# Sums of squares for the layer and final norms taken in the load and PLE stages of a two-layer encoder trunk

**Profiler page.** One profiled execution on the slowest core, in us unless ns is written; L12 is line 12 of the kernel. 1 busy time (PEld: TensorE's weight loads), 2 busy tenths in 40 slices (PEclk: granted clock), 3 DMA queues, 4 the chain that ended last, 5 costly groups with the idle time before them and its releaser, 6 DMA issues.

```text
span 3240.5 us, 52027 instructions; the slowest of 8 cores (3209.4 to 3240.5 us)
## 1 busy us (share of the span) xinstructions
PE 2396.5 (74%) x16960; PEld 1348.8 (42%) x16960; DVE 1580.8 (49%) x3081; ACT 1325.0 (41%) x2141; POOL 207.0 (6%) x569
## 2 busy tenths in 40 slices
PE   2497755899598766699755977649986977558996
PEld 2343344454344345454443433435433433435444
DVE  4325554236725556227664345542475355542375
ACT  3312255653412247453432223657433223556433
POOL 1200000000200000100002000000002000000000
PEclk8598878899798779899856978789997988789997
DMA  4653232420434231620156522342204622333202
GB/s 115 128 108 67 82 99 61 121 33 8 62 97 77 72 115 31 157 34 7 45 183 114 117 57 85 90 112 61 37 4 77 118 62 80 96 84 93 37 4 111
DMA packets 261638, 254.44 MB, mean 79 GB/s; under 512 B 94464, under 2 KB 233728, under 8 KB 259584
## 3 DMA queue, kind: packets, MB, share of 16 engines
q1 hardware_dynamic: 175488, 198.68, 19.7%
q0 software_dynamic: 85888, 52.44, 13.1%
HBM read 208.90 MB, written 94.57 MB: 94 GB/s over the span
## 4 chain that ended last, share of the span: by engine, by line
PE 58%; DVE 13%; ACT 9%; DMA 8%; issue 7%; SPq 3%; POOL 1%; DVEq 1%; ACTq 0%; POOLq 0%
PE psa L258 56%; ACT sb_PT L229 4%; SPq L255 3%; PE psa L262 3%; DMA sb_qn<-qb 2%; DVE sb_PT L232 2%; ACT sb_sq L229 2%; DVE sb_f32a L232 2%; DMA sb_xs<-x 1%; DMA y<-sb_yst 1%; DVE sb_u L242 1%; DVE sb_hT L242 1%; DMA sb_qtB<-qTa 1%; DVE sb_hb L232 1%; DVE sb_on L232 1%
## 5 line engine op out<-in xcount | busy, mean ns | idle before, releaser
L258 PE MATMUL psa<-sb_hbf,sb_wg 128*128 128x512 bf16 x1664 | 385.2, 395 | 19.8 <-ACT sb_vbaug L229 19.8
L229 ACT ACTIVATE sb_PTb<-psa 128x512 bf16<-128x512 f32 (+3 forms) x640 | 305.8, 532 | 205.0 <-PE psa L258 197.6
L229 ACT ACTIVATE sb_PT<-psa 128x640 bf16<-128x640 f32 (+2 forms) x576 | 302.9, 586 | 104.3 <-PE psa L258 93.2
L258 PE MATMUL psa<-sb_wg,sb_hbf 128*128 128x512 bf16 x1536 | 333.1, 379 | 2.3 <-ACT sb_vaug L229 1.7
L258 PE MATMUL psa<-sb_qn,sb_kn 128*128 128x512 bf16 (+3 forms) x640 | 226.3, 361 | 105.8 <-DMA sb_qn<-qb 105.8
L232 DVE TENSOR_TENSOR sb_PT<-sb_PT,sb_Et 128x384 bf16<-128x384 bf16 (+2 forms) x512 | 170.5, 337 | 199.1 <-ACT sb_PT L229 193.4
L258 PEld LDWEIGHTS psa<-sb_hbf,sb_wg 128*128 128x128 bf16 x1664 | 168.0, 101 | 236.4 <-issue 56.8
L258 PE MATMUL psa<-sb_vres,sb_PT 128*128 128x65 bf16 x2240 | 157.9, 198 | 124.1 <-DVE sb_PT L232 105.2
L258 PE MATMUL psa<-sb_hb,sb_wpg 128*128 128x512 bf16 x1024 | 246.7, 385 | 0.0
L258 PE MATMUL psa<-sb_dg,sb_ones_f 128*128 128x128 f32 x512 | 136.2, 413 | 131.8 <-DVE sb_dg L236 102.9
L249 DVE RECIPROCAL sb_rcpb<-psa 128x2 f32<-128x2 f32 x128 | 21.7, 169 | 421.4 <-PE psa L258 336.9
(11 more groups left out here) (128 smaller groups left out, 3575.4 us busy)
## 6 DMA issues: line engine op xcount, KB each, us to landing
sb_wg<-w_in POOLq DMA_DIRECT2D x20, 1024.0 KB, 12.1
sb_xs<-x SPq DMA_DIRECT2D x32, 512.0 KB, 3.6
y<-sb_yst SPq DMA_DIRECT2D x32, 512.0 KB, 2.7
qb<-sb_ost SPq DMA_DIRECT2D x96, 128.0 KB, 1.7
va<-sb_vaug SPq DMA_DIRECT2D x64, 130.0 KB, 1.9
sb_vres<-va SPq DMA_DIRECT2D x16, 520.0 KB, 7.3
vb<-sb_vbaug SPq DMA_DIRECT2D x64, 129.0 KB, 2.3
sb_vbres<-vb SPq DMA_DIRECT2D x16, 516.0 KB, 11.3
```

Of the source, the lines that this page charges most:

```text
L229: S.op("act", lambda h: h.activation(out=out, in_=in_, func=func, **kw), reads=reads, writes=writes)
L258: S.op("pe", lambda h: h.matmul(out, lhsT=lhsT, rhs=rhs, start=start, stop=stop, skip_group_check=skip), reads=reads, writes=writes, inc=last)
```

**Starting point.**

| what | value |
|---|---|
| profiled execution, time | 3242.1 us |
| its span on the slowest core | 3240.5 us |
| spans of the eight cores | 3209.4 to 3240.5 us |
| granted clock of TensorE, mean of a core | 0.859 to 0.872 |
| PE (matmul) busy | 2396.5 us, 74% |
| DVE (VectorE) busy | 1580.8 us, 49% |
| ACT (ScalarE) busy | 1325.0 us, 41% |
| POOL (GpSimd) busy | 207.0 us, 6% |
| squares of hT slabs into sq, sq2 | 32 of 3.6 us |

**Task.**

```python
def rmsnorm(x, g):
    y = xf * lax.rsqrt(jnp.mean(xf * xf, axis=-1, keepdims=True) + EPS)
    return y * g

h = x
for i in range(2):
    z = rmsnorm(h, norm_mix[i]) @ w_in[i]                 # the norm at the head of a layer
    ...                                                   # two attentions, gated
    h = h + mixed @ w_out[i]
    gate = sigmoid(rmsnorm(h, norm_ple[i]) @ w_pg[i] + b_pg[i])
    h = h + (p[i] @ w_pe[i]) * gate                       # PLE: per-layer embedding
return rmsnorm(h, norm_final)
```

**Modification.** It adds a tile rcolP (128 x 16, f32) that keeps the raw sum of squares of every token over the stages. In the load, ScalarE squares each token-major tile of x and accumulates along the row into a column of rcolP. In the output-with-PLE stage, NS_A(t) squares the finished slab t of hT after PLE(t), and NS_B(t) sums it on TensorE and copies the sums to rcolP, one slab later in the program order. The head of a layer and the final norm then only scale rcolP; their squares and sums are gone. The norm inside the PLE stage (STATS_A, STATS_N1) stays as it is.

```diff
                 for i in range(NT):
                     b = i % 2
                     dma(xs[b][:], x_d[s, i * 128:(i + 1) * 128, :], [], [xs_r[b]], f"d_xs{b}")
+                    ACT(xsq[:], xs[b][:], AF.Square, [xs_r[b]], [xsq_r, rcolP_r], accum_out=rcolP[:, i:i + 1])
                     for g in range(2):
...
                     for t in range(NSLAB):
                         sl = slice(t * SL, (t + 1) * SL)
                         TT(hbf[:, :, sl], hT[:, :, sl], bc_last(gmix[:, l, :], SL), ALU.mult, [hT_r[t], par_r], [hbf_r[t]])
-                        ACT(sq[:, :, :], hT[:, :, sl], AF.Square, [hT_r[t]], [sq_r])
-                        norm_cols(lambda c, j: sq[:, c, j * 128:(j + 1) * 128], [sq_r], 8, 4, t * 4, 1.0 / DM, rcol, rcol_r)
+                    TS(rcol[:, :], rcolP[:, :], 1.0 / DM, ALU.mult, [rcolP_r], [rcol_r])
                     rsqrt_cols(rcol[:, :], rcol_r)
...
+                        def NS_A(t):
+                            sl = slice(t * SL, (t + 1) * SL)
+                            ACT(sqN[:, :, :], hT[:, :, sl], AF.Square, [hT_r[t]], [sqN_r])
+
+                        def NS_B(t):
+                            for j in range(4):
+                                for c in range(8):
+                                    mm(PS[2][:, 8 + j:9 + j], sqN[:, c, j * 128:(j + 1) * 128], ones_b[:, 0:1], c == 0, c == 7,
+                                       [sqN_r, const_r], [PR[2]], c == 7)
+                            COPY(rcolP[:, t * 4:(t + 1) * 4], PS[2][:, 8:12], [PR[2]], [rcolP_r])
+
                         OPh(0, list(range(8)))
                         for t in range(NSLAB):
                             STATS_A(t)
                             if t + 1 < NSLAB:
                                 OPh(t + 1, [0, 1, 2, 3])
+                            if t >= 1:
+                                NS_B(t - 1)
                             STATS_N1(t)
                             if t + 1 < NSLAB:
                                 OPh(t + 1, [4, 5, 6, 7])
                             STATS_BC(t)
                             PLE(t)
+                            NS_A(t)
+                        NS_B(NSLAB - 1)
...
                 for t in range(NSLAB):
                     sl = slice(t * SL, (t + 1) * SL)
-                    ACT(sqf[:, :, :], hT[:, :, sl], AF.Square, [hT_r[t]], [sqf_r])
-                    norm_cols(lambda c, j: sqf[:, c, j * 128:(j + 1) * 128], [sqf_r], 8, 4, 0, 1.0 / DM, rcf, rcf_r)
+                    TS(rcf[:, :], rcolP[:, t * 4:(t + 1) * 4], 1.0 / DM, ALU.mult, [rcolP_r], [rcf_r])
                     rsqrt_cols(rcf[:, :], rcf_r)
```

More of the change, by code:

```diff
@@ L292, in build_program @@
         par_r = Region("params")
+        rcolP = SB(top, "rcolP", [128, NT], F32)
+        rcolP_r = Region("rcolP")
         MEMSET(ident_f[:], 1.0, [], [const_r])
@@ L338, in build_program @@
                 xs_r = [Region(f"xs{i}") for i in range(2)]
+                xsq = SB(ph, "xsq", [128, DM], BF16)
+                xsq_r = Region("xsq")
                 posi = SB(ph, "posi", [128, SEQ], I32)
@@ L416, in build_program @@
                     hbf_r = [Region(f"hbf{t}") for t in range(NSLAB)]
-                    sq = SB(ph, "sq", [128, 8, SL], BF16)
-                    sq_r = Region("sq")
                     rcol = SB(ph, "rcol", [128, NT], F32)
@@ L906, in build_program @@
                         sq2_r = Region("sq2")
+                        sqN = SB(ph, "sqN", [128, 8, SL], BF16)
+                        sqN_r = Region("sqN")
                         rc2 = SB(ph, "rc2", [128, 4], F32)
@@ L1005, in build_program @@
                 gfin_r = Region("gfin")
-                sqf = SB(ph, "sqf", [128, 8, SL], BF16)
-                sqf_r = Region("sqf")
                 rcf = SB(ph, "rcf", [128, 4], F32)
```

**Forecast.** TensorE was taken to bound most of the kernel (74% busy, 58% of the chain of waits). PLE stages 65, heads -8, final norm -8, load +3 made 52 us, so 3288; partly counting clock loss, 3291 us, range 3268 to 3314.

**Effect.** The edit cost 2.5% of the run time.

The changed kernel takes 3326.39 us, the median of 10 runs, beside 3238.73 us for the kernel before on the same chips. The ratio is 1.0249, with a 95% interval of 1.0211 to 1.0287: slower by 2.5%, 81 us, where 52 to 55 were forecast.

What follows compares the result with a forecast made beforehand.

Steps and rivals of the forecast that it cites:

- The direction and the mechanism: Whole kernel: moved squares and sums cost what each new place cannot hide; chances faster 0.01, within 2% 0.70, slower 0.29.
- TensorE's half clock behind the new waits: Longer waits let TensorE's clock fall, 1.1 to 1.7 us in twelve places, about 3304 us; strongest way to over 2% slower.
- The head of a layer saves 2 us, not 20.: Layer head: VectorE's four gain products remain and hold back the sums' scaling; 2 us saved in each of four layers, 8 in all.
- Slabs 1 and 2 late by 3.4 us each.: PLE stage: new square stands before the next slab's square on ScalarE, so the output projection resumes 3.4 us late.
- Slab 3 late by 4.3 us: PLE stage, slab 3: the same wait for two squares and the column sums, about 4.3 us.
- the end by 5.1 us: End of PLE stage: last square, sums and copy stand alone before the barrier, 3.6 + 1.0 + 0.5 = 5.1 us.
- The final norm saves about 4 us a sequence.: Final norm: loses the square and sums at its head, about 4 us in each sequence, 8 in all.
- The load grows by 0 to 5 us, counted as 3.: Load: a square of about 1.1 us a tile fits into ScalarE's idle time, costing 0 to 5 us.

**Why the prediction fell short.**

The forecast was 3291 us, from a sum of 52 us for the likeliest case, with 3314 us as the upper bound. Measured were a ratio of 1.0249, which makes 3317 us of the 3236 that the forecast started from, and a median of 3326 us. The direction and the mechanism were right; two terms of the sum were too small, TensorE's half clock behind the new waits and the load.

**The main cause.** The changed kernel loses its time in the output-with-PLE stage, 20.1 us in each of four, 80.5 us, of which the other stages give 10 back. The new square of a finished slab (512 tokens) stands in ScalarE's order before the square that the stage's own norm waits for, so TensorE's sums wait for two squares in a row. With the new square behind the old one, its sums behind the second half of the output projection, and nothing else changed, the kernel was 52.0 us shorter (3243.2 against 3295.2 us as the mean of the cores). Of what was left in that stage, 5.2 us in each is the last slab's square, sums and copy in front of a barrier. With them behind the barrier in two of the four stages, these lost their 5.2 us and the next head grew by 0.4. The Trainium skill, "Perfetto Trace Analysis", section "Tensor Engine Instruction (MATMUL, LD_WEIGHTS)", says that ScalarE and VectorE work strictly in the order of issue. The trace agrees for ScalarE: the old square's input was ready, and it started 3.52 us after the new one, when that ended.

**The head of a layer saves 2 us, not 20.** Right: the root starts 2.5 us earlier. The forecast was that VectorE's four gain products, 17.4 us, stay and hold the root back, and they did. What went is the wait for the sums: square and sums of a slab had taken 4.96 us in a row, a product takes 4.42.

**Slabs 1 and 2 late by 3.4 us each.** This is the term that was mis-sized: they were late by 5.12 and 5.29 us. The 3.4 us of waiting were right. With the wait in front of the second group of sums filled with 12 matmuls whose result nobody reads, the slabs were late by 3.16 and 3.52 us. The other 1.8 to 2.0 us are TensorE's clock. After the wait the granted clock was 0.51 for 5.1 us, so that four matmuls took 1.91 us instead of 1.03, and behind the filled wait it was 1.00. Eight such places make 14.9 us. The prediction named this as the way to over 2%, priced it at 1.1 to 1.7 us in twelve places, 16 us, and then let only 3 us of it into the time. The kernel before had shown the same thing in front of its last slab, where eight matmuls took 2.96 us instead of 1.89. The Trainium skill, "TensorE: Matmul & The Clock Gate", section "Wait — 56ns, not 53.3ns?", gives 426.7 ns from start to start of 512-column matmuls at 1.2 GHz and 215.7 ns at 2.4 GHz. The trace agrees: 3152.70 to the next four matmuls at 3154.41 us are 428 ns each, and 3158.00 to 3158.86 are 215 ns.

**Slab 3 late by 4.3 us, the end by 5.1 us.** 3.92 and 5.22 us were measured. Up to TensorE's first gate matmul slab 3 was late by the 4.3 us. It had its half clock before the change too, and less of that fell on the gate's first matmuls after: VectorE's first product came 2.7 us behind the first of them instead of 3.1, and 2.1 in the other slabs. So only eight of the twelve places cost more than the wait.

**The final norm saves about 4 us a sequence.** 4.0 were measured.

**The load grows by 0 to 5 us, counted as 3.** It grew by 8.3, 6.2 in the first sequence and 2.2 in the second; the first load began 1.4 us sooner in that execution, and behind the exponentials it lost 7.5. The step that failed was to compare the square's 1.1 us with ScalarE's idle time in the steady run of tiles. What counted was who holds a buffer. Each of the two buffers of x had been released by TensorE's transposes, the second at 37 us. Now each also waits for a square on ScalarE, which comes to it only when the exponentials end at 55.7 us, so tiles 2 and 3 were no longer loaded ahead. With these two squares left out, 3.7 of the 7.5 us were gone. The rest, and the second load's 2.2 us, stay open.

The terms as measured: 52 forecast, + 14.4 for slabs 1 and 2, + 5.3 for the load, - 1.5 for slab 3, + 2.7 for the rest of the PLE stage, - 2.5 for heads and final norm together with small differences in the stages behind them, which is the 70.4 us between the two profiled executions. The ratio says 81 us, and no term here stands for the other 10.

**What to carry to other kernels.**

Work moved off the path into "idle" time of an in-order engine has a place in that engine's order: look at what stands right behind it and who waits for that, and put it behind. The price of a wait of TensorE here was the wait and the half-clock stretch after it, 3.3 and 1.9 us; if the trace before shows that stretch anywhere, it belongs into the sum and not only into the risk. A new reader of a double buffer joins the engines that release it, so ask what its engine does at that moment: here two squares cost 3.7 us in this way. And work in front of a barrier, where nothing else is left to do, is exposed in full (5.2 us here), while right behind the barrier it may run beside a longer engine (0.4 us).

**What the hardware showed beyond that.**

TensorE's clock fell to 0.51 behind a wait of 0.54 us, 32 one-column matmuls (0.94 us) and a wait of 2.75 us. With twelve 512-column matmuls in place of the second wait (2.75 us of them) it was 1.00 behind the same one-column matmuls.

A square of 128x1024 with an accumulated row sum takes as long as a plain one of its size in the same kernel (median 1.06 us both) and brings a second instruction of 0.19 us that reads the accumulator.
